# HGRN2 layer: one order of head stages for each engine, and the gate multiplied onto the outputs in PSUM

### Which function is being tuned?

```python
def layer_c(h, p, s_c, lb, norm_w, w_in, c_norm_w, w_out, ple_w, ple_g):
    u = rmsnorm(h, norm_w) @ w_in
    q, fx, v, gate = jnp.split(u, [HK_C, 2 * HK_C, 2 * HK_C + D_C], axis=-1)
    g = jnp.logaddexp(jnp.log(lb), jnp.log1p(-lb) + jax.nn.log_sigmoid(fx))
    k = (1.0 - lb) * jax.nn.sigmoid(-fx)
    o, new_c = hgrn2_scan(q * (DK_C ** -0.5), k, v, g, s_c)   # S = exp(g) S + k v ; o = q S
    o = o * lax.rsqrt(jnp.mean(o * o, axis=-1, keepdims=True) + EPS)
    o = o.reshape(Bsz, L, D_C) * c_norm_w * jax.nn.silu(gate)
    h = h + o @ w_out
    return per_layer_embed(h, p, ple_w, ple_g), new_c
```

### What does the change do?

The single table becomes one table per engine and per pass, and the stages ln, exp and A are split (k, B, gm, sc; q, kt; e1, em, sce, eg; kt, A), each part with its own position. The norm weight and the gate are no longer multiplied onto c_rs once the norm is there; a new stage og multiplies them onto the output straight from PSUM into c_B and gives the pair free, and fin multiplies c_B with c_rs from SBUF. The scan into c_B now waits for the output of head h-2 and not for its q. The orders of branches A and B are written as tables per engine with the same positions, and some waits are written out there and in layer C. Two pairs of SBUF tiles change places.

```diff
-HEAD = {"g": 0.0, "f": 0.22, "ln": 0.40, "q": 0.42, "fs": 0.34, "hk": 0.60, "hl": 0.62, "exp": 0.75, "hd": 0.97, "hkv": 1.05, "A": 1.16, "hc": 1.20,
-        "kv": 1.36, "S": 1.38, "ho": 1.50, "o": 1.74, "hn": 1.95, "fin": 2.05}
-
-
-def head_order(ps):
-
-
-    out = [(h + at, st, h) for h in range(16) for st, at in HEAD.items() if ps == 1 or st not in ("fs", "hk", "hl", "hd", "hkv", "hc", "ho")]
+HEAD0 = {
+    "pe": {"f": 0.0601, "g": 0.1265, "q": 0.573, "A": 1.1439, "kt": 1.1901, "kv": 1.4094, "o": 1.974, "hn": 2.0235},
+    "act": {"f": -0.2588, "g": -0.1235, "ln": -0.1089, "q": 0.4483, "e1": 0.6184, "em": 0.6986, "kt": 0.7702, "sce": 0.7991, "o": 1.5043,
+            "hn": 1.7386},
+    "dve": {"B": 0.1382, "gm": 0.4812, "k": 0.5321, "q": 0.6163, "kt": 0.7186, "sc": 0.7736, "A": 0.7885, "kv": 1.1034, "S": 1.1377, "og": 1.7207,
+            "fin": 1.8075},
+    "pool": {"f": -1.0728, "g": -0.8854, "q": -0.2706},
+}
+HEAD1 = {
+    "pe": {"g": -0.0395, "f": 0.4023, "fs": 0.4035, "q": 0.4937, "hk": 0.5114, "kt": 1.0041, "hkv": 1.0125, "A": 1.0245, "kv": 1.4029, "ho": 1.4599,
+           "o": 1.5333, "hn": 1.8468, "hns": 1.952},
+    "act": {"g": 0.1207, "f": 0.3542, "fs": 0.3615, "ln": 0.4197, "eg": 0.5315, "q": 0.6499, "e1": 0.7682, "em": 0.8274, "sce": 0.8514, "hd": 1.1569,
+            "kt": 1.2411, "hc": 1.2504, "ho": 1.478, "o": 1.7571, "hn": 1.8394},
+    "dve": {"B": 0.4539, "k": 0.4673, "gm": 0.4746, "hk": 0.5406, "sc": 0.9664, "kt": 0.9896, "q": 1.0027, "hkv": 1.0817, "A": 1.2452, "kv": 1.4102,
+            "S": 1.4226, "og": 1.7535, "fin": 2.0145},
+    "pool": {"g": -0.415, "hl": 0.0461, "f": 0.555, "q": 0.615},
+}
+PAIR0 = {
+    "pe": {"v0": -0.1706, "v1": 0.5556},
+    "act": {"v0": -0.4231, "v1": 0.0157},
+    "dve": {},
+    "pool": {"v1": -0.2826},
+}
+PAIR1 = {
+    "pe": {"v0": -0.5033, "v1": 0.4997},
+    "act": {"v0": -0.305, "v1": 0.6515},
+    "dve": {"v1": 0.479},
+    "pool": {"v1": -0.1694},
+}
+OUT0 = {"pool": 8.054, "dve": 8.872, "pe": 9.236}
+OUT1 = {"pe": 9.0487, "pool": 9.0787, "dve": 9.1283}
+UNIT_S = {
+    "pool": {"su": -0.2751},
+    "dve": {"sr": 1.1004},
+}
+ONCE0 = {
+    "pe": {"sx": -2.1057, "sf": 16.9086},
+    "act": {"sf": 16.01},
+    "dve": {"se": -3.2178, "sx": -0.1735, "sf": 15.817, "sg": 16.7166},
+    "pool": {},
+}
+
+
+def head_order(ps, engine):
+
+
+    out = [(h + at, st, h) for h in range(16) for st, at in (HEAD0, HEAD1)[ps][engine].items()]
+    out += [(2 * p + at, st, p) for p in range(8) for st, at in (PAIR0, PAIR1)[ps][engine].items()]
     if ps == 0:
-        out += [(-0.90, "se", 0), (0.05, "sx", 0), (16.00, "sf", 0), (16.50, "sg", 0)]
-        out += [(0.90 + 0.44 * n, "su", n) for n in range(32)] + [(1.34 + 0.44 * n, "sr", n) for n in range(32)]
-    for p in range(8):
-        out += [(2 * p - 0.42, "v0", p), (2 * p + 0.58, "v1", p)]
-    out += [(9.10 + 0.25 * c, "op", c) for c in range(8)]
-    out += [(15.80, "pt", 0), (15.90, "pt", 1)]
+        out += [(at, st, 0) for st, at in ONCE0[engine].items()]
+        out += [(at + 0.44 * n, st, n) for n in range(32) for st, at in UNIT_S.get(engine, {}).items()]
+    if engine in (OUT0, OUT1)[ps]:
+        out += [((OUT0, OUT1)[ps][engine] + 0.25 * c, "op", c) for c in range(8)]
+    if engine in ("pe", "act"):
+        out += [(15.80, "pt", 0), (15.90, "pt", 1)]
     return [(st, i) for _, st, i in sorted(out)]
...
-                for st, h in head_order(ps):
+                for st, h in head_order(ps, "pe"):
...
-                    elif st == "A":
+                    elif st == "kt":
...
                         i.then_inc(*p_kt.up(ps, h))
+                    elif st == "A":
                         pb = bank.take_pair("A", "A", ps, h)
                         pe.wait_ge(*bank.emptied(0))
                         pe.wait_ge(*bank.emptied(1))
+                        pe.wait_ge(*d_kt.at(ps, h))
                         pe.wait_ge(*d_q.at(ps, h))
...
                         if h > 2:
-                            act.wait_ge(*d_cm.at(ps, h - 3))
+                            act.wait_ge(*d_f1.at("s" if ps else ps, h - 3))
...
                         bank.empty(act, "v", ps, h, u)
-                    elif st == "exp":
-                        if ps == 1:
-                            act.wait_ge(*a_ln.at(ps, h))
-                            if h > 1:
-                                act.wait_ge(*l_hs.at("S", h - 2))
-                            A.activation(out=hs_eg[s][:], in_=c_g[s][:, TH:TH + NS], func=AF.Exp).then_inc(*a_hs.up("eg", h))
+                    elif st == "eg":
+                        act.wait_ge(*a_ln.at(ps, h))
+                        if h > 1:
+                            act.wait_ge(*l_hs.at("S", h - 2))
+                            act.wait_ge(*a_hs.at("d", h - 2, 7))
+                        A.activation(out=hs_eg[s][:], in_=c_g[s][:, TH:TH + NS], func=AF.Exp).then_inc(*a_hs.up("eg", h))
+                    elif st == "sce":
                         act.wait_ge(*d_sc.at(ps, h))
+                        if h > 1:
+                            act.wait_ge(*d_Sb.at(ps, h - 2))
                         A.activation(out=c_sce[s][:], in_=c_sc[s][:], func=AF.Exp).then_inc(*a_sce.up(ps, h))
+                    elif st == "e1":
                         act.wait_ge(*d_g.at(ps, h))
                         A.activation(out=c_B[s][:], in_=c_g[s][:, 0:TH], func=AF.Exp).then_inc(*a_e1.up(ps, h))
+                    elif st == "em":
                         act.wait_ge(*a_e1.at(ps, h))
                         A.activation(out=c_g[s][:, 0:TH], in_=c_g[s][:, 0:TH], func=AF.Exp, scale=-1.0).then_inc(*a_em.up(ps, h))
-                    elif st == "A":
+                    elif st == "kt":
                         act.wait_ge(*p_kt.at(ps, h))
...
-                    elif st == "ln":
+                    elif st == "k":
                         dve.wait_ge(*a_ln.at(ps, h))
                         V.tensor_scalar(out=c_sg[s][:, 0:n], in0=c_sg[s][:, 0:n], scalar1=dv[:, 48 + h:49 + h], scalar2=dv[:, 32 + h:33 + h], op0=ALU.mult,
                                         op1=ALU.add).then_inc(*d_k.up(ps, h))
+                    elif st == "B":
+                        dve.wait_ge(*a_ln.at(ps, h))
                         if h > 1:
-                            dve.wait_ge(*d_q.at(ps, h - 2))
+                            dve.wait_ge(*d_cm.at(ps, h - 2))
                         V.tensor_tensor_scan(out=c_B[s][:], data0=onesF[:, 0:1].to_broadcast([128, TH]), data1=c_g[s][:, 0:TH], initial=0.0, op0=ALU.mult,
...
+                    elif st == "gm":
                         dve.wait_ge(*d_B.at(ps, h))
                         dve.wait_ge(*d_sc.at(ps, "0", 1))
...
+                    elif st == "sc":
...
-                    elif st == "exp":
+                    elif st == "q":
                         dve.wait_ge(*a_e1.at(ps, h))
                         dve.wait_ge(*a_q.at(ps, h))
                         V.scalar_tensor_tensor(out=c_q[s][:], in0=c_q[s][:], scalar=QSCALE, in1=c_B[s][:], op0=ALU.mult, op1=ALU.mult).then_inc(*d_q.up(ps, h))
+                    elif st == "kt":
                         dve.wait_ge(*a_em.at(ps, h))
                         dve.wait_ge(*d_k.at(ps, h))
                         if h > 1:
+                            dve.wait_ge(*p_kt.at(ps, h - 2))
                             dve.wait_ge(*p_A.at(ps, h - 2))
                         V.tensor_tensor(out=c_kt[s][:], in0=c_sg[s][:, 0:TH], in1=c_g[s][:, 0:TH], op=ALU.mult).then_inc(*d_kt.up(ps, h))
                     elif st == "A":
...
+                    elif st == "og":
+                        dve.wait_ge(*a_osq.at(ps, h))
+                        dve.wait_ge(*a_g.at(ps, h))
+                        dve.wait_ge(*d_q.at(ps, h))
+                        pb = bank.of("o", ps, h)
+                        V.scalar_tensor_tensor(out=c_B[s][:], in0=pb, scalar=vcol("c_norm_w", h), in1=c_sgate[h % 3][:, 0:TH], op0=ALU.mult,
+                                               op1=ALU.mult).then_inc(*d_f1.up(ps, h))
+                        bank.empty(dve, "o", ps, h)
+                        if ps == 1:
+                            dve.wait_ge(*a_hs.at("o", h, 0))
+                            V.scalar_tensor_tensor(out=hs_o[s][:], in0=hs_o[s][:], scalar=vcol("c_norm_w", h), in1=c_sgate[h % 3][:, TH:TH + NS], op0=ALU.mult,
+                                                   op1=ALU.mult).then_inc(*d_f1.up("s", h))
                     elif st == "fin":
                         dve.wait_ge(*a_rs.at(ps, h))
-                        V.scalar_tensor_tensor(out=c_rs[:, 0:n], in0=c_rs[:, 0:n], scalar=vcol("c_norm_w", h), in1=c_sgate[h % 3][:, 0:n], op0=ALU.mult,
-                                               op1=ALU.mult).then_inc(*d_f1.up(ps, h))
                         dve.wait_ge(*d_f1.at(ps, h))
                         if h == 12:
                             dve.wait_ge(*p_out.at("c_out", ps, 0, 7))
```

(97 more changed lines are left out.)

1 line of the change is left out of this document (removed), and 6 rows, old and new, of tables (BLOCK_A, CHUNK_B).

### Where does the old version spend its time?

The page is one execution under the profiler, slowest core; times in us unless marked ns, Lnnn a source line. Parts: engine busy times, 40 slices in busy tenths (PEclk is TensorE's granted clock), DMA queues, the critical chain, the costliest instruction groups (busy, mean ns, idle before and its releaser), DMA issues.

```text
span 2181.1 us, 31181 instructions; the slowest of 8 cores (2161.3 to 2181.6 us)
## 1 busy us (share of the span) xinstructions
PE 1602.0 (73%) x10471; PEld 879.6 (40%) x10650; DVE 1327.4 (61%) x1984; ACT 1143.8 (52%) x1666; POOL 302.8 (14%) x265
## 2 busy tenths in 40 slices
PE   5977686687666677667879986767777777857587
PEld 4433343333443444433434433333444444434344
DVE  3444589734777765673545458963577666657545
ACT  3667646633545534352448764653466665456423
POOL 1000000001445443520000000000111101101000
PEclk8999897898888899887989988789899999989699
DMA  9041520135656558444621362034666556545422
GB/s 183 3 55 23 88 40 1 30 49 70 85 94 92 92 82 108 81 84 105 108 56 21 50 95 40 1 49 49 78 106 107 107 117 95 93 90 111 112 57 79
DMA packets 230864, 162.90 MB, mean 75 GB/s; under 512 B 8547, under 2 KB 222863, under 8 KB 230646
## 3 DMA queue, kind: packets, MB, share of 16 engines
q0 software_dynamic: 114448, 80.26, 30.3%
q1 hardware_dynamic: 116262, 80.66, 14.2%
HBM read 205.65 MB, written 35.82 MB: 111 GB/s over the span
## 4 chain that ended last, share of the span: by engine, by line
PE 45%; DVE 21%; ACT 15%; issue 14%; DMA 3%; DVEq 1%; POOL 0%; SPq 0%; ACTq 0%; another core or an unknown queue 0%; POOLq 0%
PE pb L676 15%; PE pb L970 5%; PE pb L1013 5%; PE pb L846 5%; PE pb L1142 3%; DVE c_U L2157 2%; DVE c_B L2102 2%; ACT hs_S L1633 2%; PE pb L790 1%; DVE Rm L1921 1%; PE pb L1161 1%; ACT sq L1280 1%; PE pb L816 1%; DVE c_rs L2171 1%; PE pb L1169 1%
## 5 line engine op out<-in xcount | busy, mean ns | idle before, releaser
L676 PE MATMUL pb<-xnT,wb 128*128 128x512 bf16 x2361 | 581.6, 400 | 31.8 <-ACT xbcT L1368 6.9
L676 PEld LDWEIGHTS pb<-xnT,wb 128*128 128x128 bf16 x2432 | 244.5, 103 | 330.9 <-issue 94.1
L970 PE MATMUL pb<-mixT,wb 128*128 128x512 bf16 x501 | 127.5, 413 | 20.9 <-DVE mixT L2182 10.8
L846 PE MATMUL pb<-mixT,wb 128*128 128x512 bf16 x498 | 119.9, 394 | 31.0 <-DVE mixT L1863 10.9
L1142 PE MATMUL pb<-wb,xnT 128*128 128x256 bf16 x1024 | 121.0, 278 | 14.2 <-ACT c_q L1600 12.2
L1013 PE MATMUL pb<-xnT,wb 128*128 128x512 bf16 x499 | 123.7, 390 | 3.5 <-DVE hT L1887 1.6
L2231 POOL DMA_DIRECT2D wb<-c_w_in x64 | 57.6, 904 | 436.7 <-PE pb L665 194.9
L1142 PEld LDWEIGHTS pb<-wb,xnT 128*128 128x128 bf16 x1024 | 100.9, 100 | 32.4 <-issue 15.6
L1161 PE MATMUL pb<-identB,c_kt 128*128 128x128 bf16 x256 | 30.2, 291 | 101.6 <-DVE mixT L2182 96.5
L1988 DVE TENSOR_TENSOR plesg<-plesg,pb 128x512 f32<-128x512 f32 x64 | 44.0, 687 | 91.6 <-ACT plesg L1528 88.2
L2157 DVE SCALAR_TENSOR_TENSOR c_U<-c_U,c_sce,pb 128x128 f32<-128x128 f32 x224 | 77.7, 347 | 23.7 <-DVE c_U L2157 0.5
(11 more groups left out here) (335 smaller groups left out, 3506.2 us busy)
## 6 DMA issues: line engine op xcount, KB each, us to landing
wb<-c_w_in POOLq DMA_DIRECT2D x64, 512.0 KB, 12.4
wb<-ab_w_in POOLq DMA_DIRECT2D x18, 1024.0 KB, 13.3
hs_S<-sc SPq DMA_DIRECT2D x32, 512.0 KB, 5.5
cs<-hs_S SPq DMA_DIRECT2D x32, 512.0 KB, 3.9
xin<-xp SPq DMA_DIRECT2D x4, 2048.0 KB, 15.5
wb<-ab_w_out POOLq DMA_DIRECT2D x8, 1024.0 KB, 11.6
wb<-ple_gate POOLq DMA_DIRECT2D x8, 1024.0 KB, 11.2
s_S<-sbs SPq DMA_DIRECT2D x32, 256.0 KB, 5.1
```

The costliest lines, as they stand in the source:

```text
L676: i = T.matmul(pb[:, 512 * u:512 * u + 512], lhsT=wt[:, kc, fcol:fcol + 128], rhs=xnT[:, kc, 512 * u:512 * u + 512], start=kc == 0, stop=k ...
L846: i = T.matmul(pb[:, t0:t0 + 512], lhsT=w[:, k, (c % 4) * 128:(c % 4) * 128 + 128], rhs=mixT[:, slots[k], t0:t0 + 512], start=k == 0, stop ...
L970: i = T.matmul(pb[:, 512 * c:512 * c + 512], lhsT=w[:, k, f0:f0 + 128], rhs=mixT[:, slot(k), 512 * u:512 * u + 512], start=k == 0, stop=k ...
```

### How long did it take before?

| what | value |
|---|---|
| time, median of 3 runs | 2176.92 us (2171.76 to 2205.53) |
| span of the profiled execution, slowest core | 2181.6 us |
| TensorE busy | 1602.0 us, 73% |
| VectorE busy | 1327.4 us, 61% |
| ScalarE busy | 1143.8 us, 52% |
| GpSimd busy | 302.8 us, 14% |
| mean granted TensorE clock, core 0 | 0.883 of full |
| DMA | 162.90 MB, 75 GB/s |

### Faster or slower?

Faster: a run takes 6.0% less time than it did.

With the change the kernel takes 2047.58 us (median of 5 runs) beside 2175.30 us for the kernel before on the same chip. The ratio is 0.940, interval 0.9375 to 0.9425: about 130 us less. Some executions in which one die ran at a lower granted clock (up to 2151 us) are left out of the ratio.

What follows compares the result with a forecast made beforehand. It took layer C to be bound by a per-head chain through in-order queues, mostly VectorE's, with neither TensorE nor VectorE full. Gains of 45 us (pass 0) and 49 (pass 1) gave 2177 - 94 = 2083 us, range 2025 to 2150.

Steps and rivals of the forecast that it cites:

- That TensorE's wait for the old head's output ends: Layer C, pass 0: TensorE's transpose no longer waits for mixT, which holds the PSUM pair; 89.5 us removed.
- A freed wait is seldom paid out whole, because the VectorE loop itself remains: Layer C: only part of the freed waits is gained; pass 0 counted at 2.8 us for 16 heads, 45 us.
- the VectorE loop: Layer C, pass 0: chain through in-order queues, mostly VectorE, from c_U to TensorE's transpose, a head every 27.3 us.
- VectorE's 19.3 us a head as a floor: Layer C, pass 0: VectorE keeps as many full-width multiplies, so its 19.3 us of 27.3 a head is the floor.
- Pass 1, 49 us: Layer C, pass 1: three quarters of TensorE's 65.8 us wait for ScalarE's c_sgate is gained, 49 us.
- Layers A and B keep their order: Layers A and B: order unchanged, with added waits taken to be met already; no gain or cost in the sum.
- The new wait of the scan for the output of head h-2: Layer C: the scan of head h+2 waits for head h's output, since c_B carries the gated product; listed as added.
- The slower outcome named in the prediction (2270 us): Layer C: VectorE stands 3 us a head before the output multiply, 32 times, about 2270 us; slower by over 2% 0.06.
- 45 + 49 = 94: Layer C: 45 us gained in pass 0 and 49 in pass 1, 94 us off the kernel's 2177.

### Why was the prediction right in direction and range, and where its sum was off?

The prediction was 2083 us, range 2025 to 2150; 2047.58 was measured.

**The main cause.** In layer C (16 heads a pass, four engines that each work through their own queue in order) two things had to come together: the output's PSUM pair is freed right behind its square instead of behind the norm chain, and each queue is laid out so that little stands between that release and what waits for it. Medians of layer C, passes 0 and 1: 446.1 and 484.2 us before, 431.5 and 455.2 with the new queue orders alone, 413.4 and 474.8 with the new end of a head alone, 369.9 and 423.3 with both. Alone the halves give 43.6 and 42.1 us, together 137.1 (on cores 4 to 7 alone 49.9, 42.1 and 133.1; cores 0 to 3 had a lower granted clock in the run with the queue orders alone), so 41 to 51 us come only from the two together. With everything changed but the pair held until the last multiply the kernel took 2082.46 us and layer C 39 us more, which is the worth of the early release itself once the queues are new.

**That TensorE's wait for the old head's output ends: right.** 89.5 us in pass 0 became 1.1 us. TensorE and VectorE do the same work as before (1602.0 and 1608.4 us, 1327.4 and 1326.6).

**"A freed wait is seldom paid out whole, because the VectorE loop itself remains": the step that failed.** It gave pass 0 only 2.8 us a head, the two multiplies in the old loop, 45 us in all, though the wait itself ran to 6.9 us a head (89.5 us over 13); 76.2 were measured. The new end alone, in the old queues, gave 32.7. With the new queues the loop did not remain: the mask moved ahead of the last multiply on VectorE (that queue put back alone costs 19.9 us in pass 0), a 4.4 us projection between the chunk scores and the state matmuls moved away on TensorE (that queue was not put back alone in pass 0, so its share is not shown), and ScalarE's queue was fitted to both (put back alone, with one small exponential later than it was, it costs 51.5 us). The prediction had named the wait and hadn't asked what the new tables put between the freed event and the next link. VectorE's 19.3 us a head as a floor held: the new period is 23.1 us (369.9 / 16).

**Pass 1, 49 us (three quarters of TensorE's wait for c_sgate, the SiLU gate) from ScalarE's order: a size off by a fifth, and only part of the cause.** 60.9 were measured, and the wait for c_sgate fell from 65.8 to 24.0 us, 42 and not 49. The three quarters had no row behind them, and that the stage gained nearly as much is in part luck. With the new queue orders and the old end of a head this wait fell to 2.8 us, yet the pass gained only 29.0, because TensorE then waited 42.4 us for the old head's output, for which it had waited 3.5 before the change: here too the early release was needed, and holding the pair until the last multiply costs 12.8 us. TensorE's old order in pass 1 costs 30.6 us. ScalarE's was not put back in pass 1, so its share is not shown; what speaks for it is that the wait for c_sgate came back (53.8 us) with all four old queues, and not with VectorE's (18.2) or TensorE's (30.8) old queue alone.

**"Layers A and B keep their order": wrong in one queue.** The positions of branch A differ by offsets of 0.001 between the engines' tables, and these break ties: three neighbouring pairs in ScalarE's queue change places (the other queues of branches A and B keep their order). The prediction put nothing there; the stage gave 11.2 us, and with the three pairs swapped back the kernel took 2060.51 us. Comparing the sorted lists, not the positions, would have shown it.

**The new wait of the scan for the output of head h-2: no cost seen.** The slower outcome named in the prediction (2270 us), in which the scan stands behind a late output multiply, did not come: in pass 0 VectorE's scan waits once, 16.1 us, for ScalarE's logarithm of the gate.

**The sum.** 45 + 49 = 94 was forecast, 137 came in layer C and 11 outside it by the stage medians; the interval of the ratio says 125 to 136 for the whole kernel. The stage times are of one execution each, so they don't add up to the ratio exactly. The term that was off most is pass 0's (45 against 76.2).

### What carries over to other kernels?

When several in-order engines pass a head around, price an early release and a new order together: here each alone gave about a third of what both gave. Ask of every freed wait what its consumer's queue holds ahead of it, and when one engine's queue is changed, fit the neighbours': in pass 0 ScalarE's old queue (one small exponential apart) beside three new ones made the stage 421.4 us long, four old ones 413.4. A wait that shrinks doesn't tell what the stage gains: with the new queues and the old end, one wait of pass 1 fell by 63 us and another grew by 39. When sorted tables stand for program order, compare the sorted lists engine by engine, since ties move work.

### What did the runs show of the hardware?

**A fuller TensorE got a higher clock.** In pass 0 of layer C the granted clock went from 0.86 (560 to 1000 us, before) to 0.94 (545 to 905, after). With half of the change it lay between: 0.87 to 0.89 on cores 4 to 7 with the new queue orders alone, 0.89 to 0.91 with the new end alone (560 to 900 us). Before the change, after 6.68 us of idle:

```profile
748.37 1.01 PE L1161 MATMUL pb<-identB,c_kt 128*128 128x128 bf16 x8 [6.68 <-DVE mixT L2182]
749.18 1.06 PE L1169 MATMUL pb<-c_q,c_kt 128*128 128x128 bf16 x8
750.03 4.64 PE L676 MATMUL pb<-xnT,wb 128*128 128x512 bf16 x16
754.96 3.62 PE L676 MATMUL pb<-xnT,wb 128*128 128x512 bf16 x16
```

The granted clock is 0.50 from 748.3 to 751.8 us, the lower of the two levels (1.2 GHz, of 2.4), and 0.98 from 751.8 to 758.4. So the 8 transposes, the 8 score matmuls and the first few projection matmuls ran at the low level. A group of 8 takes 0.61 us and one of 16 projections 3.62 at the high one, so this head paid some 1.9 us (0.40 + 0.45 + 1.02, an estimate from these durations, which overlap a little) as a second price of the idle stretch. The Trainium skill, page "TensorE: Matmul & The Clock Gate", section "The HAM clock gate (the "warmup" mystery)", says that the gate lets half or all of the clock pulses through depending on how busy the array has been; the trace agrees, with 0.50 granted behind 6.68 us of idle and 0.94 over the stage once the idle stretches are gone. The load isn't all that counts: with the new queue orders alone, cores 0 to 3 had 0.80 in this stage at the same work for which cores 4 to 7 had 0.87 to 0.89.

**VectorE slows beside GpSimd, but only for some operand kinds.** Pass 0, where GpSimd works on the samples' state (tile views after: shortest, median, longest in ns; the last line is the last multiply before the change, with one operand in PSUM):

```profile
L2220 DVE TENSOR_TENSOR c_kt<-c_sg,c_g x16: 1207/1908/3909, 545.8 to 903.6; 128x1024 bf16<-128x1024 f32 x16
L2179 DVE TENSOR_SCALAR c_sg<-c_sg,dv x16: 801/1754/1767, 541.9 to 900.9; 128x1024 f32<-128x1024 f32 x16
L2280 DVE TENSOR_TENSOR mixT<-c_rs,c_B x15: 1207/1215/3817, 569.3 to 907.4; 128x1024 bf16<-128x1024 f32 x15
L2263 DVE SCALAR_TENSOR_TENSOR c_B<-pb,vt,c_sgate x15: 1270/1271/1277, 566.2 to 904.7; 128x1024 f32<-128x1024 f32 x15
...
L2182 DVE TENSOR_TENSOR mixT<-c_rs,pb x16: 1220/1222/1222, 579.6 to 1003.9; 128x1024 bf16<-128x1024 f32 x16
```

c_kt, from two SBUF tiles, takes up to 3.9 us for 1.2 us of work; og, whose first operand is in PSUM, never leaves 1.27, and the last multiply never left 1.22 while it read PSUM and takes up to 3.8 now that it reads two SBUF tiles. In pass 1, where GpSimd is busy 63 of 410 us and not 203 of 360, c_kt takes 1204 to 1226 ns. The Trainium skill, page "SBUF — State Buffer", section "SBUF: two separate sides", says that a VectorE operation with two SBUF inputs or in a two-port mode takes turns with a GpSimd operation that reads SBUF on a shared pair of ports, as an exclusive lock; these rows agree as to which operands are slowed (1207 to 3909 ns against 1270 to 1277). VectorE's busy total did not grow (1327.4 and 1326.6 us), so in sum the change added none of this.
